# mLSTM core: row sums through GpSimd and one product with ones per unit, inverse as an exponential of a logarithm

## The diff under test

The weights get a third buffer. GpSimd adds the weights of the four steps of a unit into one 512-wide tile (`total`, the former `tap`), behind the masks. In place of four products with ones per unit, TensorE makes one of all 512 columns from `total`; it stands with the spread of the floor in a new function `weights_summed`, which TensorE calls for a unit in the second step of the next one. VectorE's reciprocal goes: after the maximum (`bound_total`, in the third step) ScalarE takes the logarithm and then the exponential of its negative (`invert`, in the fourth step), and VectorE's `finish` moves to the fourth step. The small copy at the end of a forward unit goes.

```diff
-                k, inner, "spread bounded exped masked qk_done prob_ready pv_done floor_spread den_ready "
-                "den_step h_ready")
+            tiles = raw[:, :, :].rearrange("p a b -> p (a b)")[:, 0:7 * T].rearrange("p (a t) -> p a t", a=7)
+            dist, prob, den = tiles[:, 0:2, :], tiles[:, 2:5, :], tiles[:, 5:7, :]
+            total = tap
+            (spread, bounded, exped, masked, qk_done, prob_ready, pv_done, added, den_done, floor_spread, den_ready,
+             logs, inverse, den_step, divided, h_ready) = semaphores(
+                k, inner, "spread bounded exped masked qk_done prob_ready pv_done added den_done floor_spread "
+                "den_ready logs inverse den_step divided h_ready")
             block = inner.enter_context(nc.Block())
             UNITS = 2 * H
             STEPS = UNITS * NT
@@ -2640,16 +2641,17 @@
                     pe.wait_ge(prob_ready, s + 1)
                     if s % NT == 0 and u >= 2:
                         pe.wait_ge(h_ready, u - 1)
-                    pr = prob[:, s % 2, ts]
-                    pe.matmul(k.ps[:, 4 + u % 2, ts], v_tok[:, j, h * P:(h + 1) * P], pr, start=(s % NT == 0),
-                              stop=(s % NT == NT - 1))
-                    pe.matmul(k.ps[:, 6 + u % 2, ts], k.const("ones"), pr, start=(s % NT == 0),
-                              stop=(s % NT == NT - 1)).then_inc(pv_done, 1)
-                    if s % NT == NT - 1:
-
-                        pe.wait_ge(bounded, s + 1)
-                        pe.matmul(bank(k.ps, u % 2), k.const("ident", H)[:, h:h + 1].broadcast_to([H, P]),
-                                  m_[:, back, :], start=True, stop=True).then_inc(floor_spread, 1)
+                    pe.matmul(k.ps[:, 4 + u % 2, ts], v_tok[:, j, h * P:(h + 1) * P], prob[:, s % 3, ts],
+                              start=(s % NT == 0), stop=(s % NT == NT - 1)).then_inc(pv_done, 1)
+
+                def weights_summed(u):
+                    back, h = u % 2, u // 2
+                    pe.wait_ge(bounded, NT * (u + 1))
+                    pe.matmul(bank(k.ps, u % 2), k.const("ident", H)[:, h:h + 1].broadcast_to([H, P]),
+                              m_[:, back, :], start=True, stop=True).then_inc(floor_spread, 1)
+                    pe.wait_ge(added, NT * (u + 1))
+                    pe.matmul(bank(k.ps, 6 + u % 2), k.const("ones"), total[:, u % 2, :], start=True, stop=True)\
+                        .then_inc(den_done, 1)
 
                 for s in range(STEPS):
                     u, back, h, j, ts = place(s)
@@ -2664,28 +2666,57 @@
                               start=True, stop=True).then_inc(qk_done, 1)
                     if s:
                         weigh(s - 1)
+                    if s % NT == 1 and u:
+                        weights_summed(u - 1)
                 weigh(STEPS - 1)
+                weights_summed(UNITS - 1)
 
             @block.gpsimd
             def _(pool):
+                def add(s):
+                    u, back, h, j, ts = place(s)
+                    o, w = total[:, u % 2, ts], prob[:, s % 3, ts]
+                    pool.wait_ge(prob_ready, s + 1)
+                    if s % NT == 0:
+                        if u >= 2:
+                            pool.wait_ge(den_done, u - 1)
+                        pool.tensor_copy(o, w).then_inc(added, 1)
+                    else:
+                        pool.wait_ge(added, s)
+                        pool.tensor_tensor(o, o, w, ALU.add).then_inc(added, 1)
+
                 for s in range(STEPS):
                     u, back, h, j, ts = place(s)
                     pool.wait_ge(exped, s + 1)
                     d = dist[:, s % 2, j * P:(j + 1) * P]
                     pool.tensor_tensor(d, d, k.const("ge" if back else "le"), ALU.mult).then_inc(masked, 1)
+                    if s:
+                        add(s - 1)
+                add(STEPS - 1)
 
             @block.scalar
             def _(act):
                 def absolute(u):
-                    act.wait_ge(pv_done, NT * (u + 1))
-                    act.activation(den[:, u % 2, :], bank(k.ps, 6 + u % 2), ACT.Abs).then_inc(den_ready, 1)
+                    act.wait_ge(den_done, u + 1)
+                    act.activation(den[:, u % 2, :], bank(k.ps, 6 + u % 2), ACT.Abs).then_inc(den_step, 1)
+
+                def invert(u):
+                    d = den[:, u % 2, :]
+                    act.wait_ge(den_ready, u + 1)
+                    act.activation(d, d, ACT.Ln).then_inc(logs, 1)
+                    act.wait_ge(logs, u + 1)
+                    act.activation(d, d, ACT.Exp, scale=-1.0).then_inc(inverse, 1)
+
                 for s in range(STEPS):
                     u, back, h, j, ts = place(s)
                     act.wait_ge(bounded, s + 1)
                     act.activation(dist[:, s % 2, ts], dist[:, s % 2, ts], ACT.Exp, scale=-1.0).then_inc(exped, 1)
                     if s % NT == 2 and u:
                         absolute(u - 1)
+                    if s % NT == 3 and u:
+                        invert(u - 1)
                 absolute(UNITS - 1)
+                invert(UNITS - 1)
 
             @block.vector
             def _(dve):
@@ -2693,27 +2724,26 @@
                     u, back, h, j, ts = place(s)
                     dve.wait_ge(masked, s + 1)
                     dve.wait_ge(qk_done, s + 1)
-                    if s >= 2:
-                        dve.wait_ge(pv_done, s - 1)
-                    dve.tensor_tensor(prob[:, s % 2, ts], dist[:, s % 2, ts], k.ps[:, 2 + s % 2, ts], ALU.mult)\
+                    if s >= 3:
+                        dve.wait_ge(pv_done, s - 2)
+                        dve.wait_ge(added, s - 2)
+                    dve.tensor_tensor(prob[:, s % 3, ts], dist[:, s % 2, ts], k.ps[:, 2 + s % 2, ts], ALU.mult)\
                         .then_inc(prob_ready, 1)
+
+                def bound_total(u):
+                    dve.wait_ge(den_step, u + 1)
+                    dve.tensor_tensor(den[:, u % 2, :], den[:, u % 2, :], bank(k.ps, u % 2), ALU.max)\
+                        .then_inc(den_ready, 1)
 
                 def finish(u):
                     back, h, d = u % 2, u // 2, den[:, u % 2, :]
-                    dve.wait_ge(den_ready, u + 1)
-                    dve.wait_ge(floor_spread, u + 1)
-                    dve.tensor_tensor(d, d, bank(k.ps, u % 2), ALU.max).then_inc(den_step, 1)
-                    dve.wait_ge(den_step, 3 * u + 1)
-                    dve.reciprocal(d, d).then_inc(den_step, 1)
-                    dve.wait_ge(den_step, 3 * u + 2)
+                    dve.wait_ge(inverse, u + 1)
                     if back:
-                        dve.tensor_tensor(d, d, bank(k.ps, 4 + u % 2), ALU.mult).then_inc(den_step, 1)
-                        dve.wait_ge(den_step, 3 * u + 3)
+                        dve.tensor_tensor(d, d, bank(k.ps, 4 + u % 2), ALU.mult).then_inc(divided, 1)
+                        dve.wait_ge(divided, h + 1)
                         dve.tensor_tensor(y[:, h, :], y[:, h, :], d, ALU.add).then_inc(h_ready, 1)
                     else:
                         dve.tensor_tensor(y[:, h, :], d, bank(k.ps, 4 + u % 2), ALU.mult).then_inc(h_ready, 1)
-                        dve.wait_ge(h_ready, u + 1)
-                        dve.tensor_copy(d[:, 0:1], y[:, h, 0:1]).then_inc(den_step, 1)
 
                 for s in range(STEPS):
                     u, back, h, j, ts = place(s)
@@ -2726,8 +2756,11 @@
                     if s:
                         weight(s - 1)
                     if s % NT == 2 and u:
+                        bound_total(u - 1)
+                    if s % NT == 3 and u:
                         finish(u - 1)
                 weight(STEPS - 1)
+                bound_total(UNITS - 1)
                 finish(UNITS - 1)
```

## What the kernel has to compute

```python
dmat = where(lower, b[t] - b[s] + i[s], -inf)
mt   = maximum(inter, dmat.max(-1))
sqk  = einsum('bhtd,bhsd->bhts', q, k) * exp(dmat - mt)
num  = ... + einsum('bhts,bhsv->bhtv', sqk, v)
den  = ... + sqk.sum(-1)
ht   = num / maximum(abs(den), exp(-mt))
```

## Where the time went without the edit

| | before |
|---|---|
| median of 3 runs | 4522.98 us (4518.65 to 4529.73) |
| profiled execution: its own time | 4517.42 us |
| profiled execution: span | 4515.6 us |
| PE busy (matmul) | 3981.2 us, 88% |
| DVE busy (VectorE) | 2125.9 us, 47% |
| ACT busy (ScalarE) | 1528.2 us, 34% |
| POOL busy (GpSimd) | 177.5 us, 4% |

### One profiled run, no edit

How to read it: one execution, slowest core, us unless ns; L and a number is a source line. 1 busy time by engine, 2 the same in 40 slices (tenths; PEclk the granted TensorE clock), 3 DMA queues, 4 the chain that set the end, 5 groups by cost and what they waited for, 6 DMA issues and landing times. The chain is left out here.

```text
span 4515.6 us, 52659 instructions
## 1 busy us (share of the span) xinstructions
PE 3981.2 (88%) x20988; PEld 3029.3 (67%) x20988; DVE 2125.9 (47%) x3144; ACT 1528.2 (34%) x2334; POOL 177.5 (4%) x201
## 2 busy tenths in 40 slices
PE   7888578879989998888889989998889799998998
PEld 5455467668768775465667868876556467777876
DVE  5855565574432325545556433233545545543232
ACT  4543222533332224224344322223314434332222
POOL 0002331000000000100000000000000000000000
PEclk9898679979999998899999999999889999999999
DMA  3011001103323222010102322322111012232222
GB/s 105 10 54 38 2 2 53 61 16 114 97 75 98 80 83 66 14 61 24 38 27 84 93 86 89 98 75 75 42 38 47 15 38 71 89 94 79 94 79 69
DMA packets 82626, 279.14 MB, mean 62 GB/s; under 512 B 9072, under 2 KB 9456, under 8 KB 82160
## 3 DMA queue, kind: packets, MB, share of 16 engines
q1 hardware_dynamic: 82272, 276.08, 19.5%
q10 hardware_dynamic: 144, 0.15, 0.0%
HBM read 274.10 MB, written 2.10 MB: 61 GB/s over the span
## 5 line engine op out<-in xcount | busy, mean ns | idle before, releaser
L524 DVE TENSOR_TENSOR weights_lo_r<-raw_weights,weights_hi_r 128x1024 fp32r<-128x1024 f32 (+2 forms) x554 | 629.7, 1137 | 1859.8 <-ACT weights_hi_r L518 1859.6
L589 PE MATMUL ps<-xn_hi,weights_hi_r 128*128 128x512 f32 x2944 | 1196.6, 406 | 116.5 <-DVE xn_r L584 47.9
L518 ACT ACTIVATE weights_hi_r<-raw_weights 128x1024 fp32r<-128x1024 f32 (+2 forms) x554 | 547.5, 988 | 2038.5 <-PE ps L591 2007.1
L591 PE MATMUL ps<-xn_hi,weights_lo_r 128*128 128x512 f32 x2944 | 1163.1, 395 | 0.0
L590 PE MATMUL ps<-xn_r,weights_hi_r 128*128 128x512 f32 x2752 | 1085.6, 394 | 0.0
L589 PEld LDWEIGHTS ps<-xn_hi,weights_hi_r 128*128 128x128 f32 x2944 | 562.8, 191 | 282.9 <-issue 119.8
L591 PEld LDWEIGHTS ps<-xn_hi,weights_lo_r 128*128 128x128 f32 x2944 | 562.4, 191 | 121.6
L590 PEld LDWEIGHTS ps<-xn_r,weights_hi_r 128*128 128x128 f32 x2752 | 525.8, 191 | 113.6 <-issue 9.8
L589 PE MATMUL ps<-hidden_hi,weights_hi_r 128*128 128x512 f32 x528 | 224.6, 425 | 31.9 <-DVE hidden_r L584 31.9
L590 PE MATMUL ps<-hidden_r,weights_hi_r 128*128 128x512 f32 x528 | 214.6, 406 | 0.0
L591 PE MATMUL ps<-hidden_hi,weights_lo_r 128*128 128x512 f32 x528 | 214.5, 406 | 0.0
(11 more groups left out here) (414 smaller groups left out, 5136.4 us busy)
## 6 DMA issues: line engine op xcount, KB each, us to landing
raw_weights<-in_w_ffn_dram SPq DMA_DIRECT2D x132, 512.0 KB, 3.7
raw_weights<-in_w_down_dram SPq DMA_DIRECT2D x48, 512.0 KB, 3.5
raw_weights<-in_w_out_dram SPq DMA_DIRECT2D x24, 512.0 KB, 3.7
raw_weights<-in_w_down_dram SPq DMA_DIRECT2D x24, 384.0 KB, 3.1
raw_weights<-in_w_hgrn_dram SPq DMA_DIRECT2D x16, 512.0 KB, 3.5
raw_weights<-in_w_mix_ssm_dram SPq DMA_DIRECT2D x16, 512.0 KB, 3.7
raw_weights<-in_w_a_qk_dram SPq DMA_DIRECT2D x16, 512.0 KB, 3.5
raw_weights<-in_w_d_qk_dram SPq DMA_DIRECT2D x16, 512.0 KB, 3.5
```

Source lines behind the costliest of these rows:

```text
L518: act.activation(self.k.w_hi[:, g % 2, 0:chunk.width], self.k.raw[:, slot, 0:chunk.width], ACT.Copy)\
L524: dve.tensor_tensor(self.k.w_lo[:, g % 2, 0:chunk.width], self.k.raw[:, slot, 0:chunk.width], self.k.w_hi[:, g % 2, 0:chunk.width].bitcast ...
L589: pe.matmul(out, w_hi, x_hi, start=start, stop=False)
L591: return pe.matmul(out, w_lo, x_hi, start=False, stop=stop)
```

## A guess before measuring

A loop of waits through VectorE, TensorE and ScalarE was taken to bound the mLSTM cores. Per unit +0.8 - 2.3 + 2.8 = +1.3 us, +21 us for 16 units, about +19 us after lighter TensorE work: 4542 us, range 4514 to 4568 us.

## On the chip

The edit cost 0.62% of the run time.

| | before | after |
|---|---|---|
| median | 4520.81 us (4 runs, 4515.62 to 4529.73) | 4550.33 us (4 runs, 4543.59 to 4551.78) |
| profiled span | 4515.6 us | 4549.7 us |
| DVE busy | 2125.9 us | 2075.0 us |
| ACT busy | 1528.2 us | 1590.4 us |
| POOL busy | 177.5 us | 219.3 us |

The change costs 29.5 us: the ratio is 1.0062, 95% interval 1.0048 to 1.0077. The length of a core is read from the timeline, from VectorE's first distance to the end of its last addition into y (before: 1832.64 to 1944.37 us; after: 1838.08 to 1967.08 us). Both cores together grew from 226.2 to 257.5 us, by 31.3 us. So the loss lies in the cores. The rest of the 34.1 us between the two spans, 2.8 us, lies outside them: the first core begins 5.4 us later, and 2.7 us of that come back behind it; nothing was changed there.

What follows compares the result with a forecast made beforehand.

Steps and rivals of the forecast that it cites:

- the credit for lighter TensorE work: TensorE in the mLSTM cores: less work there lowers the loss over 16 units from +21 us to about +19 us.
- the row sums come late: VectorE at the maximum: sums arrive after TensorE's in-order work and ScalarE's absolute value, some 2.8 us of new wait per unit.
- the wait for the spread maxima: VectorE in the mLSTM cores: this wait of 2.27 us a unit disappears beneath the wait for the inverse.
- The inverse: ScalarE's logarithm and exponential with two table loads, 3.9 us against VectorE's 3.35 us reciprocal: 0.8 us worse per unit.
- a table that serves both functions: ScalarE: without 2.57 us of loads a unit the sum turns to -1.3 us, kernel about 4503 us.
- its additions fit into the gaps: GpSimd in the mLSTM cores: its additions fit into the gaps, with no term in the sum per unit.

## Looking back

### Why the prediction held, and which of its steps did not

The prediction was +19 us, 4542 us, with a range of 4514 to 4568 us and a chance of 0.54 that it would be slower; 4550.33 us was measured, 29.5 us above before, a loss at the forecast place and in the forecast direction. Of the steps of its sum one failed and one was too small, and the credit for lighter TensorE work is shown by no run.

**The main cause: the row sums come late.** With the row sums through GpSimd and the single product alone (the floor's spread moved along with it), and the reciprocal left on VectorE, the kernel lost 38.4 us (4555.59 us); with the new inverse alone it gained 14.5 us (4502.74 us). With all the work of the change in place, but the wait for the late sums taken away and the floor's spread put back to the end of its unit, it stood 11.0 us below before. In the changed kernel's trace VectorE waits 61.0 us at the maximum with the floor, in the kernel before 3.8 us. The four products with ones followed each step's weights closely, so the sums were there when VectorE asked. The one product needs the last addition of the unit, and stands in TensorE's order behind the next unit's scores, a product with the values and the spread of the floor. GpSimd is not what makes it late: in every unit of the changed kernel the last addition had ended 2.2 to 4.2 us before this product began. Of the 57.2 us that the wait grew by, some 23 us came back at another wait: the floor's spread no longer stands ahead of the second step's scores, and VectorE's wait for those fell from 27.1 to 4.2 us. With the other waits for scores and masks it is 25.2 us; the 32.0 us that are left are about the whole loss in the two cores, 31.3 us.

**The size of that wait.** The prediction reckoned 2.8 us a unit at full clock. It was 3.6 us more than before, (61.0 - 3.8) / 16. In a unit at full clock (granted clock 1.00) the wait was 2.98 us, in one where part of the chain ran at half clock 3.97 us. The granted clock in the two cores was 0.72 and 0.73 after, 0.82 and 0.80 before. The Trainium skill, TensorE: Matmul & The Clock Gate, "What's actually happening", gives two levels of the clock, 1.2 and 2.4 GHz, the lower one after idling; the trace agrees in that a product that took 1.12 us at full clock took 2.07 us behind TensorE's pauses of 3.9 us and more.

**The step that failed: that the wait for the spread maxima, about 2.3 us a unit, disappears beneath the inverse.** It fell by 0.4 us a unit, from 44.2 to 37.9 us in all. The prediction let the maxima be spread while VectorE waits for the inverse. It overlooked that TensorE may not start this product before VectorE has finished the unit whose bank the maxima overwrite. The change moves that finish a step later, right ahead of the point where the maxima are wanted: TensorE stands there 3.9 to 4.6 us, and VectorE then waits out the whole product, 2.07 us at half clock. With the new inverse alone, where the finish moves in the same way, this wait was still 31.0 us.

**The inverse.** Reckoned as 0.8 us a unit worse than the reciprocal; the waits for it are 61.5 us against 53.6 us, 0.5 us a unit. The table loads stood before each logarithm and each exponential, 1.283 us each, as the program's earlier alternations of the two functions had shown. The Trainium skill, ScalarE: Activation LUTs, "Table sets: the hidden batching unit", says that one set holds both functions, so that one load would do. In this program, as compiled, the trace differs, and the measurement decides: two loads in every unit, 16 in the first core.

The one way to be wrong that the prediction named, a table that serves both functions, was priced at 4503 us. With the logarithm replaced by a copy, so that no load was left, the kernel took 4507.0 us. The 41 us that this price put on the loads were sound, as 40 us came back; but it lay 20 us below the time before, and 10.2 us were measured, since the step that failed and the wait that was too small stand in that price as well. The condition didn't hold.

**The credit for lighter TensorE work.** The sum puts it at about 2 us in all, without a reason for the size. VectorE's waits for scores and masks fell from 37.2 to 12.0 us, 1.6 us a unit, but not by lighter work: with the same TensorE work, the wait for the sums taken away and the floor's spread put back, they were 54.3 us. Nor does another run show a gain from it: that kernel stood 11.0 us below before, the one with the new inverse alone, which keeps the four products with ones, 14.5 us. Per unit the measured sum is +0.5 - 0.4 + 3.6 - 1.6 - 0.1 = +2.0 us, in place of +0.8 - 2.3 + 2.8 = +1.3 us. That the total came out near is in part luck: the 1.6 us, which the prediction didn't foresee, stood against a credit of 2.3 us of which 0.4 us came.

**GpSimd.** That its additions fit into the gaps held: VectorE waited 0.6 us for masks in the changed kernel, 3.7 us before, and 3.7 us with the wait for the sums taken away.

What stays open is how much of the loss is the lower clock. It was 0.69 to 0.76 in all runs with the single product, against 0.79 to 0.83 before and with the inverse alone. But in the run without the wait it was 0.76 and 0.75 as well, and that kernel was faster than before: the lower clock by itself does not make the loss. No run held the clock up with the wait in place, and none moved the floor's spread alone, so its share in the loss is not measured by itself. The two parts alone add up to +23.9 us, against +29.5 us together; the intervals are too wide to call the difference an effect of its own.

### What to carry to other kernels

Work taken from a busy engine gains nothing where the result then arrives later in a loop of waits: ask at which moment the consumer wants the value, and follow every instruction that an in-order engine must do before the new producer. A product built up step by step delivers early; one product at the end is cheaper and late. And before a wait is booked as hidden, look for the buffer that the hidden work needs: if the step that frees it moves later, the wait moves with it. A wait that shrinks may only have changed place: look in the order of the engine behind it for what was moved out of its way, and where that stands now.

### What the runs showed of the hardware

Two table loads and two activations on ScalarE, 3.9 us from the start of the first load to the end of the exponential, replaced a 3.35 us reciprocal and still made the kernel 14.5 us faster: on another engine they run beside VectorE's work, so that VectorE waited 38.8 us for 16 of them in place of 53.6 us of its own. GpSimd's additions took 0.46, 0.72 and 0.99 us for 128, 256 and 384 columns and the copy of 512 columns 0.61 us, and VectorE's weights of 512 columns kept their length beside them (0.69 us before and after).
